# Small TensorE jobs placed between quarters of the projection chunks, and the sample rows copied ahead of the last evacuation

**Profiler page.** How to read it: one execution, slowest core, us unless ns; L and a number is a source line. 1 busy time by engine, 2 the same in 40 slices (tenths; PEclk the granted TensorE clock), 3 DMA queues, 4 the chain that set the end, 5 groups by cost and what they waited for, 6 DMA issues and landing times.

```text
span 2049.5 us, 36126 instructions
## 1 busy us (share of the span) xinstructions
PE 1950.3 (95%) x13625; PEld 1724.1 (84%) x13625; DVE 732.8 (36%) x1439; ACT 643.2 (31%) x1186; POOL 899.9 (44%) x1196
## 2 busy tenths in 40 slices
PE   6999999999999999999889999999999999989996
PEld 6998999898979887677679988988998899867774
DVE  5245235425442556000251354044305522550003
ACT  6132223222221234222243253334334423442221
POOL 2464447345624654544314333433442444354442
PEclk9999999999999999999999999999999899989998
DMA  5454345434533442352233543445244424522422
GB/s 169 118 154 134 96 117 145 142 87 126 149 114 106 130 140 89 103 168 83 75 119 95 153 145 93 118 119 183 65 125 153 133 77 125 177 83 99 170 91 111
DMA packets 300100, 250.05 MB, mean 122 GB/s; under 512 B 14855, under 2 KB 258968, under 8 KB 297016
## 3 DMA queue, kind: packets, MB, share of 16 engines
q1 hardware_dynamic: 260256, 189.06, 31.4%
q10 hardware_dynamic: 39688, 58.83, 8.7%
HBM read 215.73 MB, written 32.57 MB: 121 GB/s over the span
## 4 chain that ended last, share of the span: by engine, by line
issue 45%; POOL 33%; PE 19%; DVE 1%; DMA 0%; POOLq 0%; ACT 0%; DVEq 0%; SPq 0%; ACTq 0%
POOL wlo L603 28%; PE proj L1036 9%; PE score L1036 5%; POOL kv L618 4%; PE scratch L1036 4%; POOL xlo L637 1%; PE proj L1039 0%; DVE mix L1800 0%; DMA xin<-in_x_prompt 0%; POOLq L601 0%; POOL mtail L631 0%; PE score L1039 0%; PE scratch L1039 0%; DVEq L168 0%; DVE ytail L1800 0%
## 5 line engine op out<-in xcount | busy, mean ns | idle before, releaser
L603 POOL TENSOR_TENSOR wlo<-wraw,whi 128x256 fp32r<-128x256 f32 x1032 | 777.3, 786 | 1101.7 <-ACT whi L667 1101.2
L1036 PE MATMUL proj<-xhi,wlo 128*128 128x268 f32 (+1 forms) x3104 | 910.5, 293 | 8.2 <-POOL wlo L603 8.1
L1036 PE MATMUL proj<-xlo,whi 128*128 128x268 f32 (+1 forms) x3104 | 897.0, 289 | 0.0
L1036 PE MATMUL proj<-xhi,whi 128*128 128x268 f32 (+1 forms) x3104 | 896.4, 289 | 0.0
L1036 PEld LDWEIGHTS proj<-xhi,wlo 128*128 128x128 f32 x3104 | 596.7, 192 | 25.1 <-issue 19.7
L1036 PEld LDWEIGHTS proj<-xlo,whi 128*128 128x128 f32 x3104 | 596.7, 192 | 0.7
L1036 PEld LDWEIGHTS proj<-xhi,whi 128*128 128x128 f32 x3104 | 595.1, 192 | 0.0
L667 ACT ACTIVATE whi<-wraw 128x1024 fp32r<-128x1024 f32 x258 | 268.1, 1048 | 674.8 <-PE proj L1036 290.1
L1464 DVE TENSOR_TENSOR tz<-proj,rstd 128x536 f32<-128x536 f32 (+1 forms) x72 | 51.2, 712 | 327.7 <-PE proj L1036 327.2
L1036 PE MATMUL proj<-wlo,xhi 128*128 128x512 f32 x256 | 102.8, 402 | 0.0
L1036 PE MATMUL proj<-whi,xhi 128*128 128x512 f32 x256 | 101.1, 395 | 0.0
(11 more groups left out here) (311 smaller groups left out, 2088.6 us busy)
## 6 DMA issues: line engine op xcount, KB each, us to landing
wraw<-in_w_in SPq DMA_DIRECT2D x192, 512.0 KB, 4.0
wraw<-in_w_out SPq DMA_DIRECT2D x64, 512.0 KB, 4.6
kv<-in_cache_k SPq DMA_DIRECT2D x128, 128.0 KB, 2.2
sst<-in_state_gla ACTq DMA_DIRECT2D x32, 512.0 KB, 5.1
out<-sst ACTq DMA_DIRECT2D x32, 512.0 KB, 3.6
kv<-in_cache_v SPq DMA_DIRECT2D x96, 128.0 KB, 2.2
vb<-v_sample_rows ACTq DMA_DIRECT2D x32, 256.0 KB, 5.5
qb<-q_sample_rows SPq DMA_DIRECT2D x32, 128.0 KB, 3.3
```

What stands on the lines that cost most here:

```text
L603: last = pool.tensor_tensor(wlo[:, slot, k:k + 2, 0:width], wraw[:, kc, k:k + 2, 0:width], whi[:, slot, k:k + 2, 0:width].bitcast(F32), AL ...
L1036: return pe.matmul(out, lhsT, rhs, start=start, stop=stop, skip_group_check=True)
```

**Starting point.**

| what | value |
|---|---|
| time, median of 3 runs | 2055.4 us (2051.17 to 2055.42) |
| the profiled execution's own time / its span | 2051.26 / 2049.5 us |
| TensorE busy | 1950.3 us (95%) |
| VectorE, ScalarE, GpSimd busy | 36%, 31%, 44% |
| third pair, 436 to 627 us: TensorE busy, granted clock | 184.96 us, 0.98 |
| second head, 1250 to 1441 us: TensorE busy, granted clock | 186.68 us, 0.96 |
| third pair, TensorE waits for cached values / key sums / V tokens / key tokens / probability copy | 3.0 / 1.3 / 0.6 / 0.5 / 0.5 us |
| one projection chunk without jobs (524.55 to 530.55 us) | 6.00 us |

**Reference program.**

```python
def even_layer(h, positions, pool_prev, kv_past, ...):
    z = rms_norm(h, pre_g) @ w_in
    u, pool_gate, q, k, v, attn_gate = split(z)
    d, pool_state = multiscale_pool(u, pool_prev, positions)
    pool_out = einsum('btgc,gcd->btgd', d, pool_w) * pool_scale
    q, k = partial_rope(q), partial_rope(k)
    o = diff_attn(q, k, v, lam)          # softmax(q0 k0) - lam * softmax(q1 k1), times v
    o = rms_norm(o, subln_g) * (1 - LAMBDA_INIT)
    mix = concat([pool_out * silu(pool_gate), o * silu(attn_gate)])
    return h + rms_norm(mix @ w_out, post_g), k, v, pool_state

def odd_layer(h, s0, ...):
    z = rms_norm(h, pre_g) @ w_in
    q, k, v, gate, lr = split(z)
    g = log_sigmoid(lr @ wa2 + ba) / 16
    o, st = gla_scan(q, k, v, g, s0)     # state = exp(g) * state + k v;  o = q state
    o = rms_norm(o, norm_g) * silu(gate)
    return h + rms_norm(o @ w_out, post_g), st
```

**Modification.** Each job in a plan may now have a point: `@1`, `@2`, `@3` put it behind that quarter of the chunk's products, and without one it stands behind the chunk as before. Jobs under slot 24 run at their points of the first chunk of the next pair or head, and after the last one inside the output projection. On VectorE the copy of the sample rows, a sum of squares and the copy of `SO` go ahead of the evacuation of the head's last tile; `sample_values(3)` comes later.

```diff
-    8: "RK0B RK1B S0A", 9: "KT0B KT1B PT0A S1A", 10: "VT0A VT1A PT1A O0A S2A", 11: "PT2A O1A S3A",
-    12: "PT3A O2A S4A", 13: "PT4A O3A", 14: "O4A VT0B VT1B", 15: "SS0A SS1A",
-    16: "S0B SG", 17: "PT0B S1B ST", 18: "PT1B O0B S2B SD", 19: "PT2B O1B S3B V0",
-    20: "PT3B O2B S4B V1 UT", 21: "PT4B O3B V2", 22: "O4B V3 PO00 PO01 VF",
-    23: "SS0B SS1B SN PO10 PO11",
+    8: "RK0B RK1B S0A", 9: "KT0B KT1B PT0A S1A", 10: "VT0A@1 VT1A@1 PT1A@2 O0A@3 S2A", 11: "PT2A@2 O1A@3 S3A",
+    12: "PT3A@2 O2A@3 S4A", 13: "PT4A@2 O3A", 14: "O4A@2 VT0B VT1B", 15: "SS0A SS1A",
+    16: "S0B SG", 17: "PT0B@3 S1B", 18: "ST@1 PT1B@2 O0B@3 S2B SD", 19: "PT2B@2 O1B@3 S3B V0",
+    20: "PT3B@2 O2B@3 S4B V1", 21: "UT@1 PT4B@2 O3B@3 V2", 22: "O4B@2 PO00@3 PO01 V3",
+    23: "VF@1 SS0B@2 SS1B@3 SN", 24: "PO10@1 PO11@1",
...
-    16: "SK0 B0 B1", 17: "OC0 SU00 SU01 SK1", 18: "OC1 SU10 SU11 B2 B3 SK2",
-    19: "OC2 SU20 SU21 SK3", 20: "OC3 SU30 SU31 B4 B5 SK4", 21: "OC4 SU40 SU41",
-    22: "B6 B7", 23: "SO SS0 SS1 SS2",
+    16: "SK0 B0 B1", 17: "OC0@2 SU00@3 SU01 SK1", 18: "OC1@2 SU10@3 SU11 SK2",
+    19: "B2@1 B3@1 OC2@2 SU20@3 SU21 SK3", 20: "OC3@2 SU30@3 SU31 B4 B5 SK4", 21: "OC4@1 SU40@3 SU41",
+    22: "B6 B7", 23: "SO@2 SS0@3 SS1", 24: "SS2@2",
...
+def operations(plan, slot, point=None):
+
+    named = [(x.split("@") + ["4"])[:2] for x in plan.get(slot, "").split()]
+    return [name for name, at in named if point is None or int(at) == point]
...
-            def chunk(n, par, kc, t0=0, w=TH):
+            def chunk(n, par, kc, between, t0=0, w=TH):
...
                         last = matmul(out, whi[:, slot, k, :], xhi[:, kt, x], start=False, stop=kt == KT - 1)
+                        if k % 4 == 3 and (a, k) != (1, HC - 1):
+                            between(2 * a + k // 4 + 1)
...
-            def out_stage(which, n0):
+            def out_stage(which, n0, rest):
...
+                        if grp == 0 and kc == 0:
+                            rest()
...
+                def behind(s, point):
+                    if s == 0 and before:
+                        before(point)
+                    for op in operations(PAIR_PLAN, s, point):
+                        run(op)
+
                 for s in range(24):
-                    chunk(n0 + s // 2, (s // 2) % 2, s % 2)
+                    chunk(n0 + s // 2, (s // 2) % 2, s % 2, lambda point: behind(s, point))
...
-                    for op in PAIR_PLAN.get(s, "").split():
-                        run(op)
+                    behind(s, 4)
+                return lambda point: behind(24, point)
...
-                    if 19 <= s < 23: sample_values(s - 19)
+                    if 19 <= s < 22: sample_values(s - 19)
                     if s == 21: window_means()
                     if s == 22:
                         gate("p0", mix[:, 2 * g, :])
                         pooled_out(0)
+                        sample_values(3)
                         sample_fold()
...
                 for c in range(24):
                     tile, done_tile = c // 2, c % 2 == 1
                     kind = HEAD_TILES[tile]
+                    if c == 23:
+                        dve.wait_ge(s_so, 8 * s + 8)
+                        dve.tensor_copy(srow, score[:, 0:GV]).then_inc(s_srow, 1)
+                        sum_tiles(1, 0, TP)
+                        dve.wait_ge(*full.at("head", "SO", s))
+                        dve.wait_ge(*free_a.at("head", "OC4", s))
+                        dve.tensor_copy(og[:, :, TP:T], bank_of("head", "SO")[:, 0:4 * NB].rearrange("p (v b) -> p v b", v=4)).then_inc(s_fd, 1)
...
```

**Effect.** Slower: a run takes 0.54% more time than it did.

With the change the kernel takes 2063.29 us (median of 8 runs, 2061.1 to 2076.37) against 2054.14 us before (8 runs, 2049.26 to 2058.18). The ratio is 1.0054, with a 95% interval of 1.0032 to 1.0076: slower by about half a per cent, and outside the range that I gave. The profiled execution took 2064.3 us of span, 14.8 us more than the one of before; single executions of either kernel differ by several microseconds.

What follows compares the result with a forecast made beforehand. The prediction took TensorE, busy 95% of the span, to bound both projection stages, so only waits and clock could give time. It summed 2055.4 - 28 (heads) + 12 (pairs) to about 2039 us, range 2018 to 2058.

Steps and rivals of the forecast that it cites:

- The softmax waits: Attention pairs: TensorE newly waits for probabilities whose transpose moves up to half a chunk; about 7 us over a pair's eight tiles.
- the fourth tile: Pairs, fourth query tile: probabilities come 5.5 us after the scores, transpose some 3.0 us after, so TensorE waits about 2.5 us.
- The waits that go: Attention pairs: waits for key sums, V tokens and probability copies disappear, worth about 4 us a pair.
- Net +3 a pair, +12 in all: Attention pairs: 7 us of new softmax waits against about 4 us of waits that go, over four pairs.
- -28 us from four heads: Close of each head: 7 of 8.3 us lost to waits and lower clock are saved, over four heads.
- the 3.2 us at the close: Close of the second head: TensorE waits 3.2 us for sample rows, their output copy and the inverse norm; inputs should now be in time.
- The way to the other side: Pairs: softmax waits longer than estimated lower the clock; +12 us a pair against -28 gives about 2075 us; slower 0.18.
- the sum's -16 us: Whole kernel: -28 us from the heads and +12 us from the pairs, taking 2055.4 to about 2039 us.

**Why the forecast was wrong.**

**The main cause.** The kernel is slower because, in the four attention pairs, TensorE now waits for the softmax. A score job still ends a chunk, but the transpose of its probabilities moved from the end of the next chunk to its half, about 3 us behind the scores, while VectorE and ScalarE need about 5 us for the widest tile. These waits are 24.5 us of the trace after, and none were there before. The forecast had them in its sum; what it left out or took too high is told below. With eight of the ten transposes of each pair put a quarter later, and the outputs behind them to the chunk's end, the waits were 4.9 us, the pairs took 741.1 instead of 761.6 us, and the kernel 2050.7 instead of 2063.3 us. With the whole plan of the pairs as before and only the heads changed it took 2042.3 us, 0.9947 of before.

**The softmax waits (forecast: 7 us a pair) were right.** They are 24.5 / 4 = 6.1 us a pair, and the fourth tile, for which I wrote 2.5 us, waits 2.33 us.

**The waits that go (forecast: 4 us a pair) came out in size, by luck in part.** Cached values went from 9.7 to 0.4 us, key sums from 4.9 and V tokens from 2.3 to nothing: 16.5 us, 4.1 a pair. But the forecast named key sums, V tokens and probability copies, which in the third pair were 1.3 + 0.6 + 0.5 = 2.4 us. The cached values, over half of what went, it did not name.

**"Net +3 a pair, +12 in all" is the step that failed.** The four pairs are 26.0 us longer, and their bracketed waits grew from 23.1 to 46.7 us. The sum left out the waits that the other moved jobs bring: for the pool products behind window means and a copy, `oT` from 2.4 to 10.5 us; `mix` 2.8 us; and for the bank behind the last transposed probabilities, which must be copied out of it first, 4.5 us. The pool products of the third pair (timeline of TensorE after):

```profile
617.35 1.14 PE L1044 MATMUL scratch<-ub,pw 128*128 128x268 f32 x4 [3.35 <-DVE oT L1621]
```

I had followed one chain of VectorE, the softmax, and not asked what the others do when their consumer moves up. The close of the pairs is a poor trade rather than the culprit: put back as before, the kernel took 2061.7 us, 1.6 less and within the noise, as the waits for cached values return, 6.5 us.

**"-28 us from four heads" counted one head too many, and each head a little too high.** From one head to the next the time fell by 4.9, 6.3 and 6.4 us, 17.6 us over three closes, against the 7 each that I wrote. The mechanism was the one forecast, by waits and clock. The windows of the second and third head (length, busy time of five engines, granted clock), before

```profile
1365.00:1556.20 191.20, 186.88 (x1430) 173.01 (x1430) 70.78 (x135) 69.60 (x138) 76.50 (x97) 0.96 0.42 124
1556.20:1747.10 190.90, 186.71 (x1431) 172.97 (x1429) 70.75 (x135) 69.61 (x138) 76.15 (x97) 0.96 0.43 126
```

and after

```profile
1389.80:1574.70 184.90, 182.02 (x1431) 168.66 (x1430) 70.98 (x136) 69.68 (x138) 76.75 (x97) 1.00 0.43 128
1574.70:1759.20 184.50, 181.74 (x1430) 168.61 (x1429) 71.01 (x136) 69.55 (x138) 77.38 (x97) 1.00 0.44 130
```

show a clock of 1.00 where it was 0.96, and the bracketed waits say 1.5 us less waiting a head (4.3 to 2.8): the 3.2 us at the close went, but two waits for the state, 1.6 us, came with the moved jobs. The fourth close gave nothing, and the last stage grew by 2.7 us, 1.4 of them by the border of the stage. There the output projection's third step waits for a chain that starts at the last sum of squares and goes through ScalarE, VectorE and GpSimd: it takes about 18 us before and after. Placing that sum behind the first step of the projection starts the chain later, and the wait for the weights' low parts grows from 2.98 to 11.06 us. With the leftover jobs ahead of both projections again the wait was 6.76 us and the kernel took 2060.4 us, 2.9 less, which is not clear of the noise. So even then part of TensorE's faster close turns into a longer wait.

**The way to the other side** that I named was longer softmax waits with a lower clock. The clock of the pairs hardly fell (1.00, 1.00, 0.98, 0.97 before and 0.99, 0.99, 0.98, 0.98 after), and the softmax waits were not longer than estimated. The time ended on that side through waits that I had not listed, through heads that gave less than 28 us, and through the hand-over to the two output projections, 4.6 and 2.7 us longer by stages, which the sum left out. By stages, the sum's -16 us became +14.6: 14.0 us of the difference lie in the pairs, 8.8 in the heads, 7.3 in the projections' stages and 0.5 at the start.

**More switches between chunk and job cost little, as far as the traces tell.** In the second pair the groups of jobs between chunk products rise from 19 to 45; of its 7.2 us more, 4.8 are bracketed waits, and the rounded clock (1.00 to 0.99) accounts for about 2. TensorE: Matmul & The Clock Gate, a page of the Trainium skill, says in its section "Step-by-step: what each phase is for" that weight loads can be pulled ahead of running products while the products stay in order. The trace fits this, with about half a microsecond left for 26 more switches, but the rounding of the clock alone is worth about one. With the close of the pairs put back a pair has seven groups fewer, and the four pairs were 2.1 us shorter while their waits fell by 5.5 us.

**What to carry to other kernels.**

A job placed earlier in the program order of a saturated engine helps only where its input is older than the new distance: list for each moved job the time from its producer's trigger to its input, over all engines between, and compare it with the products left in between. Here a quarter of a chunk, 1.5 us, decided over 12 to 13 us of the kernel. At the last turn of a loop look at what the next stage waits for: where that is a chain through other engines, a faster close can be given back, and a job that starts the chain is better not put behind the next stage's work (here it made the wait 4.3 us longer; its price in the kernel's time is not clear of the noise).

**What the runs showed of the hardware.**

The clock fell without TensorE being idle. With the heads alone changed, TensorE was busy throughout, within and behind the 16-column jobs of the third head's chunk 21, and the granted clock was at its lower level, 1.2 GHz, for most of 8 us:

```profile
1584.00:1588.00 4.00, 4.00 (x39) 3.41 (x31) 1.86 (x5) 0.00 (x0) 1.39 (x3) 1.00 1.04 341
1588.00:1592.00 4.00, 4.00 (x21) 3.87 (x21) 0.00 (x0) 0.21 (x1) 0.00 (x0) 0.63 1.04 317
1592.00:1596.00 4.00, 4.00 (x19) 3.77 (x19) 0.00 (x0) 0.00 (x0) 0.00 (x0) 0.51 0.41 158
```

From this head to the next it took 187.5 us there and 184.5 us in the full change, at 0.98 and 1.00. The clock fell behind these jobs in all three heads of this run; in the full change it fell there in the first head (0.72 from 1252 to 1258 us) and not in the next two (1.00 from 1436 to 1444 and from 1621 to 1629 us). What decides it no run here shows.
